# Five RMS norms of a two-block transformer: transposes and halves of the first two token tiles one tile later

## The edit

In TensorE's program a tile's transposes come two tiles behind its products, where they came one behind; tiles 0 and 1 are still the early ones. In VectorE's and ScalarE's loops the low and high halves of tile i - 2 stand at the end of the pass of tile i, after its norm, where those of tile i - 1 stood ahead of the end of its norm. Tiles 2 and 3 are done after the loops, as before.

```diff
             def early_T(name, src, ready, j):
 
-                if 0 < j < 3:
-                    to_T(name, src, ready, (j - 1,))
+                if j > 1:
+                    to_T(name, src, ready, (j - 2,))
...
                     gain(i, 1)
                     mean(i)
-                    if 0 < i < 3:
-                        low(name, i - 1)
                     inverse(i)
+                    if i > 1:
+                        low(name, i - 2)
                 for i in range(2, NT):
                     low(name, i)
...
                     square(i, 1)
-                    if 0 < i < 3:
-                        high(name, i - 1)
                     if i == 2:
                         stage(wat[0] + 1)
                     norm(i)
+                    if i > 1:
+                        high(name, i - 2)
                 stage(wat[0] + AHEAD)
                 for i in range(2, NT):
                     high(name, i)
```

## The computation

```python
def rms_norm(x, g, eps=NORM_EPS):
    xf = x.astype(jnp.float32)
    y = xf * lax.rsqrt(jnp.mean(xf * xf, axis=-1, keepdims=True) + eps)
    return (y * g.astype(jnp.float32)).astype(x.dtype)

def swiglu(h, w_gate, w_up, w_down):
    return (jax.nn.silu(h @ w_gate) * (h @ w_up)) @ w_down

def second_block(x, ...):
    for l in range(DEPTH):          # DEPTH = 2
        x = x + 0.5 * swiglu(rms_norm(x, ffn_norm[l, 0]), ffn_w_gate[l, 0], ffn_w_up[l, 0], ffn_w_down[l, 0])
        p = rms_norm(x, mix_norm[l]) @ w_in[l]
...
        x = x + jnp.concatenate([ya, yb, yc], axis=-1) @ w_out[l]
        x = x + 0.5 * swiglu(rms_norm(x, ffn_norm[l, 1]), ffn_w_gate[l, 1], ffn_w_up[l, 1], ffn_w_down[l, 1])
    return x
```

## Baseline

| what | before |
|---|---|
| time, median of 3 runs | 3755.83 us (3752.81 to 3764.41) |
| the profiled execution: its time, its span | 3762.38 us, 3760.5 us |
| PE (TensorE matmul) busy | 3624.1 us, 96% of the span |
| DVE (VectorE) busy | 1972.3 us, 52% |
| ACT (ScalarE) busy | 1504.2 us, 40% |
| POOL (GpSimd) busy | 1619.8 us, 43% |
| the chain that ended last | PE 84%, DVE 9%, ACT 4% |
| granted TensorE clock, mean | 0.985 |

### Profiler output for the unedited kernel

The page is one execution under the profiler, slowest core; times in us unless marked ns, Lnnn a source line. Parts: engine busy times, 40 slices in busy tenths (PEclk is TensorE's granted clock), DMA queues, the critical chain, the costliest instruction groups (busy, mean ns, idle before and its releaser), DMA issues.

```text
span 3760.5 us, 55751 instructions
## 1 busy us (share of the span) xinstructions
PE 3624.1 (96%) x23104; PEld 3010.4 (80%) x23104; DVE 1972.3 (52%) x3453; ACT 1504.2 (40%) x2665; POOL 1619.8 (43%) x883
## 2 busy tenths in 40 slices
PE   9998999999899999999999899999999999889999
PEld 8877888888688888888767788888888866778887
DVE  2355554344645544553676645543652496755552
ACT  3444333334433343333555343334333455424332
POOL 3113666421266635664322135663665322115664
PEclk9999999999999999999999999999999999999999
DMA  4102332311143234323210034323332220012332
GB/s 128 40 29 93 114 102 68 88 51 35 54 143 101 68 98 131 102 68 88 73 40 2 3 108 129 101 67 115 101 101 84 77 62 18 3 36 90 101 101 95
DMA packets 393405, 291.95 MB, mean 78 GB/s; under 512 B 17056, under 2 KB 355904, under 8 KB 393152
## 3 DMA queue, kind: packets, MB, share of 16 engines
q1 hardware_dynamic: 387728, 284.49, 25.0%
q10 hardware_dynamic: 5136, 2.70, 0.4%
q0 software_dynamic: 288, 1.18, 0.1%
HBM read 286.24 MB, written 2.10 MB: 77 GB/s over the span
## 4 chain that ended last, share of the span: by engine, by line
PE 84%; DVE 9%; ACT 4%; POOL 1%; issue 1%; ACTq 0%; DMA 0%; DVEq 0%; SPq 0%; POOLq 0%
PE ps L805 13%; PE ps L803 13%; PE ps L804 13%; PE ps L1029 4%; PE ps L1031 4%; PE ps L1030 4%; PE ps L932 3%; PE ps L929 3%; PE ps L931 3%; PE ps L1589 3%; PE ps L1057 2%; PE ps L1077 2%; PE ps L1066 1%; PE ps L1139 1%; PE ps L830 1%
## 5 line engine op out<-in xcount | busy, mean ns | idle before, releaser
L3423 POOL TENSOR_TENSOR wl<-wraw,wh 128x1024 fp32r<-128x1024 f32 (+1 forms) x424 | 1026.5, 2426 | 1583.5 <-ACT wh L2754 1582.8
L803 PE MATMUL ps<-x_T,wh 128*128 128x512 f32 (+1 forms) x2224 | 851.0, 383 | 0.0
L804 PE MATMUL ps<-x_T,wh 128*128 128x512 f32 (+1 forms) x2224 | 849.6, 382 | 0.0
L805 PE MATMUL ps<-x_T,wl 128*128 128x512 f32 (+1 forms) x2224 | 849.5, 382 | 0.0
L2754 ACT ACTIVATE wh<-wraw 128x1024 fp32r<-128x1024 f32 (+1 forms) x424 | 445.8, 1052 | 765.0 <-PE ps L805 488.5
L804 PEld LDWEIGHTS ps<-x_T,wh 128*128 128x128 f32 x2224 | 419.1, 188 | 81.1 <-issue 0.5
L803 PEld LDWEIGHTS ps<-x_T,wh 128*128 128x128 f32 x2224 | 418.9, 188 | 81.0 <-issue 0.5
L805 PEld LDWEIGHTS ps<-x_T,wl 128*128 128x128 f32 x2224 | 418.9, 188 | 80.5
L2033 DVE TENSOR_TENSOR scr<-scr,ps 128x512 f32<-128x512 f32 x132 | 90.6, 687 | 464.4 <-ACT scr L2902 464.4
L1029 PE MATMUL ps<-wh,h_T 128*128 128x512 f32 x672 | 262.4, 391 | 0.3
L1031 PE MATMUL ps<-wh,h_T 128*128 128x512 f32 x672 | 261.5, 389 | 0.0
(11 more groups left out here) (781 smaller groups left out, 6895.3 us busy)
## 6 DMA issues: line engine op xcount, KB each, us to landing
wraw<-in_ffn_w_gate_dram SPq DMA_DIRECT2D x88, 512.0 KB, 4.0
wraw<-in_ffn_w_up_dram SPq DMA_DIRECT2D x88, 512.0 KB, 3.9
wraw<-in_w_in_dram SPq DMA_DIRECT2D x82, 512.0 KB, 3.8
wraw<-in_w_gate_dram SPq DMA_DIRECT2D x44, 512.0 KB, 3.9
wraw<-in_w_up_dram SPq DMA_DIRECT2D x44, 512.0 KB, 3.9
mix<-in_ffn_w_down_dram SPq DMA_DIRECT2D x20, 1024.0 KB, 7.3
arena<-in_ffn_w_down_dram SPq DMA_DIRECT2D x12, 1024.0 KB, 6.3
wraw<-in_ffn_w_down_dram SPq DMA_DIRECT2D x24, 512.0 KB, 3.7
```

The costliest lines, as they stand in the source:

```text
L803: mm(b[:, t0:t1], wh[:, k, :], xTh[:, k, t0:t1], k == 0, False)
L804: mm(b[:, t0:t1], wh[:, k, :], xTl[:, k, t0:t1], False, False)
L805: ins = mm(b[:, t0:t1], wl[:, k, :], xTh[:, k, t0:t1], False, k == 7)
L3423: tt(wl, raw_of(w), wh.bitcast(F32), ALU.subtract).then_inc(*g.sig("w", "lo", w))
```

## A guess before measuring

The prediction took the kernel as TensorE-bound where the change acts (96% of the span). Later projection starts, net of removed waits, cost about 18 us, plus 2 us for the clock: 3776 us, between 3767 and 3786.

## Measured

Change in run time: +0.86%.

| | before | after |
|---|---|---|
| time, median of 4 runs | 3760.12 us (3752.81 to 3765.33) | 3791.41 us (3787.76 to 3792.47) |
| ratio after / before, 95% interval | | 1.0086 (1.0069 to 1.0102) |
| profiled execution, span | 3760.5 us | 3790.7 us |
| PE busy | 3624.1 us | 3631.6 us |
| granted TensorE clock, mean | 0.985 | 0.982 |

The change made the kernel slower by 31.3 us. Busy times of VectorE and ScalarE are the same within 1 us, so no work was added: TensorE waits, and then runs slowly.

A forecast was written before the change was run, and what follows sets the result against it.

The forecast's parts named there:

- three waits of 1.50 us at the first early transposes: In three of five norms TensorE idles until ScalarE has normalised tile 0; removing these waits saves at most 4.5 us in all.
- tile 1's halves come behind tile 3's norm and hold up the next projection: At each norm, VectorE and ScalarE do tile 1's halves after tile 3's whole norm, while the next projection begins with tiles 0 and 1.
- The later start of the next projection: After the norm at 2210 us, next product near 2225.4 instead of 2220.8: 4.6 us; about 18 us net over five norms.
- The 2 us added for the clock at all five holes together: Holes of 4 to 5 us ahead of the projections may lower TensorE's granted clock and cost a little more: 2 us added.
- The sum: Over the five norms: 2 x 4.3 + 2 x 3.4 + 2.8, about 18 us, plus 2 us for the clock.
- The way to the other side: Tile 1's halves come in time through VectorE and ScalarE slack; only the three waits go: 3751 us; chance of faster 0.03.

## Afterwards

### Why the prediction was wrong

The measured outcome: 3791.41 us against 3760.12, 31.3 us slower. The direction was forecast, the time was not: 3776 us was forecast, between 3767 and 3786. The main cause of the loss is the new place of tile 1's halves in ScalarE's and VectorE's order. They stand behind the whole norm of tile 3, and the next projection cannot start without them, so TensorE stands idle 5.3 to 6.4 us ahead of each of five projections, and the granted clock falls to 0.50 in each hole and stays there for the first products behind it. With the transposes alone moved the kernel took 3773.7 us; with the halves alone moved, 3798.4 us; with the whole change but tile 1's halves put ahead of tile 3's close, 3764.9 us.

Point by point:

- **The forecast that the three waits of 1.50 us at the first early transposes go** was right. TensorE's list of waits no longer has them.
- **The step that tile 1's halves come behind tile 3's norm and hold up the next projection** was right, and it is the main cause. Five stretches, one around each norm, took 92.5 us together before and 125.4 us after, 32.9 us more. Putting only those halves ahead of tile 3's close took 27.5 of them back.
- **The later start of the next projection, 4.6 us where it was worked out, and 18 us net for all five norms:** the mechanism held, the size was low. The start came 5.4 us later there, with a hole of 5.28 us, and the net without the clock measured 32.9 - 11.4 = 21.5 us. The forecast put tile 0's low half to its end at a point 11.8 us behind the start of tile 0's scaling (2220.9 less 2209.14); the close that waits for it came at 12.5 us. The missing 0.8 us is ScalarE's: it reaches the copy of the next weight 0.80 us before TensorE gives the buffer free, and tile 2's norm waits behind it. In the kernel before, the copy came later and did not wait.
- **The 2 us added for the clock at all five holes together:** this is the step that failed. The clock's cost measured 11.4 us, 2.1 to 2.4 us at every one of the five norms: the first products behind the hole ran at half rate (eight 128x256 products 1.84 us from start to start, where they took 0.95). With the holes filled by products that do no work the first products took their full-speed time, though they began as late, and the kernel took 3776.7 us, 14.7 us less than the change. The evidence was in the trace of the kernel before: where TensorE was busy 2.45 of 5 us, the next 5 us had a granted clock of 0.67. Read as a crude price, 0.67 of full speed over 5 us is 1.7 us lost per hole, or 8 us for five; the prediction did not work it out.
- **The sum:** 20.2 us were forecast and 31.3 measured. Of the 11.1 us between them 9.4 are the clock and 3.3 the later starts (21.5 less 18.2), and 1.6 us come back in the rest of the kernel. The forecast time also stood on a median of 3755.83 us for the kernel before, which is 3760.12 us with a fourth run, another 4.3 us.
- **The way to the other side, that VectorE and ScalarE have slack and the halves come in time,** did not happen. VectorE is busy 52% and ScalarE 40% of the span, but in order: the slack lies elsewhere, and ScalarE's high half had to wait for tile 3 although its transposes had lain ready since 2223.24.

The Trainium skill bears on the clock: "TensorE: Matmul & The Clock Gate", section "Part 1: The HAM clock gate", says that the array's clock is gated by how busy TensorE has been, between 2.4 GHz and 1.2 GHz. The trace agrees: the granted clock is 1.00 ahead of the hole, and single microseconds in it show 0.50, which is 1.2 GHz.

From the stretches of the changed kernel, 1 us each (us, busy time by engine, then the clock); at 1751 us TensorE has been idle since 1747.9:

```profile
1751.00:1752.00 1.00, 0.00 (x0) 0.00 (x0) 0.05 (x1) 0.91 (x1) 0.00 (x0) 1.00 0.00 0
1752.00:1753.00 1.00, 0.00 (x0) 0.00 (x0) 0.25 (x1) 1.00 (x3) 0.00 (x0) 0.65 0.00 0
1753.00:1754.00 1.00, 0.00 (x0) 0.00 (x0) 1.00 (x2) 1.00 (x2) 0.00 (x0) 0.50 0.00 0
...
1758.00:1759.00 1.00, 1.00 (x4) 0.81 (x3) 0.00 (x0) 0.00 (x0) 0.00 (x0) 0.50 1.04 220
1759.00:1760.00 1.00, 1.00 (x8) 0.82 (x8) 0.00 (x0) 0.00 (x1) 0.00 (x0) 0.94 0.78 261
```

### What to carry to other kernels

When a step is moved behind another on an engine that works in order, ask what the next stage needs first: here the next projection starts with tiles 0 and 1, so their halves must not stand behind tile 3's norm, however idle the engines are on average. Keep the transposes of a tile and the copies that take them out as separate choices; delaying one does not call for delaying the other. And price a hole on TensorE as the hole plus what the clock takes behind it: here 5.3 to 6.4 us of idle time cost another 2.1 to 2.4 us, while holes of 1.2 to 2.3 us left the clock at 1.00.

### What was not expected of the hardware

A VectorE instruction that reads both inputs from SBUF stretched when GpSimd's subtraction was under way. The gain of a tile took 0.69 us by itself, and 2.46 us where, with the copy of the next weight moved behind tile 0's high half, it began 0.44 us into a GpSimd subtraction of 2.35 us; it then ended 0.55 us behind it. The close, which has one input in PSUM, kept its 0.69 us although it began inside such a subtraction in the kernel before (2220.96, with GpSimd busy from 2219.43 to 2221.83). The Trainium skill says this in "SBUF — State Buffer", section "SBUF: two separate sides": VectorE with two SBUF inputs and GpSimd reading SBUF take an exclusive lock on one port pair, and the one that comes later is blocked for the whole instruction of the other. The trace agrees: the gain, which began second, ended only behind the subtraction. The added time stands in the gain's own duration, so no wait shows in the lists, only a longer mean. It undid what moving the weight's copy had gained, about 1.5 us at each norm.
